# The expert stage of a two-layer latent/context block as 48 written-out steps, with a tile's sum kept in PSUM over its eight heads

## Chip, cores and metric

The kernel runs on one core of a Trainium2 chip. The metric is the device time of one execution in microseconds, the median of three runs. The profile is of one further execution on the same program.

## What is computed

Two layers work on 256 latent tokens and 256 context tokens of width 1024, in float32. Layer 0 mixes by attention, layer 1 by gated linear attention. After each mixer comes a feed-forward part with product keys, and the change concerns that part alone. Layer 0 applies it to all 512 tokens (four tiles of 128), layer 1 to the latent 256 (two tiles).

```python
def peer_ffn(h, w_query, sub_keys, u, v):
    q = (t @ w_query).reshape(n_tok, PEER_HEADS, 2, PEER_HALF)      # 8 heads, halves of 128
    s = jnp.einsum('thpd,hpnd->thpn', q, sub_keys)                  # 128 scores per half
    s_top, i_top = lax.top_k(s, PEER_TOPK)                          # 16 of each half
    cand_s = s_top[:, :, 0, :, None] + s_top[:, :, 1, None, :]      # 256 sums
    best_s, best_pos = lax.top_k(cand_s, PEER_TOPK)                 # 16 experts
    experts = jnp.take_along_axis(cand_i, best_pos, axis=-1)
    gates = jax.nn.softmax(best_s, axis=-1)
    act = gelu(einsum('td,thkd->thk', tb, take(u, eb)))             # rows of u: 16384 x 1024
    return einsum('thk,thkd->td', gb * act, take(v, eb))            # rows of v: 16384 x 1024
```

So each token of a tile needs, for each of 8 heads, 16 rows of `u` and 16 rows of `v`, of 4 KB each, picked by its own indices.

## The kernel before

Each engine has its own program, and semaphores alone order them. Outside the expert stage: modulation vectors, attention (or the gated mixer), `mix_out` with the output projection, the residual and the norm of the next part, which leaves `ffn_in` (tokens by width) and, through `turn_tile` on PE and a copy on ACT, its transpose `ffn_inT`.

The expert stage of a layer goes head by head, and within a head tile by tile: a step is one head of one tile, 32 steps in layer 0 and 16 in layer 1. The steps are numbered g throughout, and `par` is the parity of the tile. The first and the last head are written out and the heads between run in a loop on each engine (`Fori`), whose semaphore targets are computed in registers. The parts of a step:

- **Query and scores** (PE L660, L684, L691; ACT L991, L996, L1001). PE multiplies a tile's `ffn_inT` by the head's query weights (1 MB, two slots in the third slot of the weight ring, loaded by SP, L795 to L819) into bank 4, turns the product into bank 5 and multiplies it by the keys into bank 6 or 7; ACT copies each out. This runs two steps ahead of the step's gathers, between combines.
- **Routing** (DVE L1506 to L1547): `route_half` twice, `route_sums`, `route_best`, `route_experts`. It finds the 16 experts and writes `idx_u`. It is spread over the dots of the step before.
- **Gathers** (POOL L1144, L1153): an indirect DMA brings 128 rows of 4 KB, one for each token. Step g issues, in turn, the 16 u gathers of g and the 16 v gathers of g - 1, each kind into a ring of 8 slots, after waits on `u_free` and `v_free`. The v gathers read `idx_v`, a copy that DVE makes (L1594). Ahead of each gather stands `hold`, a semaphore increment (L342).
- **Dots** (DVE L1576): `tensor_tensor_reduce` of a u slot with `ffn_in`, which frees the slot.
- **Weights** (ACT L1009, L1015, L1019; DVE L1549): exponentials, gelu, their product, and for each of the 16 picks a diagonal matrix `diag` (four buffers).
- **Combine** (PE L674): `diag` times a v slot, summed in two banks over the 16 picks; banks 0 and 1 or 2 and 3 by `par`. This frees the v slot.
- **Residual** (DVE L1557, `add_y`): two banks are multiplied by the gate (L1564) and added to `xs` (L1566), once for each step.

The order on each engine is that of the code. On PE, combines 0 to 3 of the step before come first, then a query product, combines 4 to 8, the turn, 9 to 13, the scores, 14 and 15. At the start of the stage PE computes the first query product of tile 0 before it turns the last tile, because L744 calls `turn_tile` for the last tile only ahead of the second product.

POOL's gathers and the step around them:

```python
def body(g, par):
    pool.wait_ge(idx_u_ready, g + 1)
    pool.wait_ge(idx_v_ready, g)
    for k in range(TOPK):
        gather_u(g, par, k)
        gather_v(g + (-1), 1 - par, k)
```

SP's queue holds the loads of query weights, and behind layer 0's the first two blocks of `gla_w_in` for the next stage.

## Time and profile before

| | |
|---|---|
| median of three runs | 3113.81 us (3113.6 to 3114.46) |
| the profiled execution | 3129.31 us, span 3127.4 us |
| mean granted TensorE clock | 0.901 |
| busy: PE, DVE, ACT, POOL | 77%, 57%, 22%, 56% |
| DMA moved | 919.69 MB, 294 GB/s over the span |
| layer 0's expert stage, first gather to last combine | 487.4 to 1999.1 us |
| layer 1's expert stage, the same | 2351.7 to 3112.4 us |

The profile's lines name an engine, a line of the code and an operation. Busy time of POOL for a gather is the making of its transfer descriptors; the transfer itself follows and lands later. "issue" is idle time for which the profile shows no releaser. A sampling of spans is one execution, so a difference of a few tenths of a per cent between executions is not read from it.

### The profile page before, as it was taken

The numbers are of one execution on the slowest core, as the hardware profiler recorded it, in microseconds if no ns is written. First come the engines' busy times: TensorE is split into PE (matmuls) and PEld (weight loads), VectorE is DVE, ScalarE is ACT, GpSimd is POOL, SyncE is SP. The second block draws the span as 40 slices with busy tenths as digits, with TensorE's granted clock in tenths as the row PEclk, the third lists the DMA queues.
The fourth block names the chain that finished last, engine by engine and source line by source line (L and its number), as shares of the span: only waits on it lengthen the run. The fifth ranks groups of instructions, "written<-read, shape, count | busy, mean of one in ns | idle before, by whom it ended". The sixth has DMA issues, their size and how long they took to land.

```text
span 3127.4 us, 27777 instructions
## 1 busy us (share of the span) xinstructions
PE 2395.1 (77%) x6625; PEld 1121.1 (36%) x6625; DVE 1784.1 (57%) x4245; ACT 677.0 (22%) x1594; POOL 1746.6 (56%) x1575
## 2 busy tenths in 40 slices
PE   4697993777777787777777777798783777777777
PEld 0145652333333333333333332344451333333322
DVE  1416536666666666676666666303646666666663
ACT  0014521222222222222222221203121222222221
POOL 0000005777777777777677777300106777777774
PEclk9899796998989998998899999897786999999999
DMA  9921016999999999999999999523018999999997
GB/s 373 381 77 55 1 41 237 365 357 374 362 362 362 364 375 370 377 364 377 403 348 366 380 357 366 208 81 109 1 34 294 370 356 366 381 375 362 370 375 288
DMA packets 281654, 919.69 MB, mean 294 GB/s; under 512 B 27079, under 2 KB 43479, under 8 KB 280615
## 3 DMA queue, kind: packets, MB, share of 16 engines
q0 software_dynamic: 225184, 823.20, 70.2%
q1 hardware_dynamic: 56336, 95.11, 8.5%
q14 instruction: 100, 0.81, 0.1%
q8 instruction: 34, 0.56, 0.1%
HBM read 917.07 MB, written 1.15 MB: 294 GB/s over the span
## 4 chain that ended last, share of the span: by engine, by line
PE 41%; DMA 21%; issue 16%; POOL 12%; DVE 7%; ACT 2%; POOLq 0%; DVEq 0%; ACTq 0%; SPq 0%
PE bank L679 22%; DMA work<-in_peer_u,idx_u 12%; PE bank L484 7%; POOL work L1155 6%; POOL work L1148 6%; DMA work<-in_peer_v,idx_v 6%; DMA wring<-in_ada_w 4%; PE bank L666 4%; PE bank L498 3%; DVE work L1576 1%; PE bank L556 1%; PE bank L534 1%; PE bank L439 1%; PE bank L617 1%; ACT diag L1023 1%
## 5 line engine op out<-in xcount | busy, mean ns | idle before, releaser
L679 PE MATMUL bank<-work,diag 128*128 128x512 f32 x3072 | 1540.2, 645 | 567.4 <-ACT diag L1023 304.6
L1576 DVE CUSTOM_DVE_ANT_0 work<-work 128x1024 f32<-128x1024 f32 x768 | 938.7, 1225 | 669.4 <-DMA work<-in_peer_u,idx_u 638.8
L679 PEld LDWEIGHTS bank<-work,diag 128*128 128x128 f32 x3072 | 591.1, 203 | 1432.1 <-issue 942.3
L1155 POOL DMA_INDIRECT work<-in_peer_v,idx_v x768 | 891.5, 1161 | 243.2 <-issue 193.5
L1148 POOL DMA_INDIRECT work<-in_peer_u,idx_u x768 | 825.9, 1075 | 288.8 <-issue 213.6
L1023 ACT ACTIVATE diag<-cst,mod_rows 128x128 f32<-128x128 f32 x768 | 292.1, 398 | 1147.3 <-PE bank L679 860.1
L484 PE MATMUL bank<-wring,work 128*128 128x512 f32 (+1 forms) x544 | 217.8, 564 | 2.2 <-ACT work L860 2.2
L1101 POOL DMA_DIRECT2D mod_rows<-mod_dram x7 | 3.9, 552 | 317.7 <-PE bank L544 235.6
L666 PE MATMUL bank<-wring,work 128*128 (+1 forms) x768 | 173.8, 379 | 1.8 <-ACT work L860 1.7
L666 PEld LDWEIGHTS bank<-wring,work 128*128 128x128 f32 x768 | 145.4, 190 | 39.9 <-issue 21.6
L484 PEld LDWEIGHTS bank<-wring,work 128*128 128x128 f32 x544 | 101.3, 197 | 118.3 <-issue 118.3
L1135 POOL TENSOR_TENSOR mod_rows<-mod_rows,work 128x1024 f32<-128x1024 f32 x2 | 5.2, 2613 | 219.6 <-DVE mod_rows L1482 219.6
L439 PE MATMUL bank<-wring,work 128*32 128x512 f32 x384 | 63.9, 779 | 60.4 <-DMA wring<-in_ada_w 60.4
L1564 DVE TENSOR_TENSOR bank<-bank,gate_rows 128x512 f32<-128x512 f32 x96 | 66.9, 697 | 54.0 <-PE bank L679 52.4
L498 PE MATMUL bank<-wring,work 128*128 128x512 f32 x192 | 85.6, 605 | 2.1 <-ACT work L860 1.1
L1198 POOL DMA_DIRECT2D mod_dram<-work x2 | 1.1, 535 | 147.3 <-DVEq L1279 147.3
L1406 DVE MEMSET work<- 128x512 f32 x1 | 0.5, 485 | 138.6 <-ACTq L349 138.6
L556 PE MATMUL bank<-work 128*128 128x64 f32 x384 | 65.0, 316 | 16.0 <-ACT work L923 15.9
L556 PEld LDWEIGHTS bank<-work 128*128 128x128 f32 x384 | 60.6, 234 | 23.9 <-issue 23.7
L1268 DVE COPY work<-bank 128x512 f32<-128x512 f32 x24 | 16.6, 691 | 91.2 <-PE bank L439 90.3
L1566 DVE TENSOR_TENSOR xs<-xs,bank 128x512 f32<-128x512 f32 x96 | 65.9, 687 | 3.3
L993 ACT ACTIVATE work<-bank 128x256 f32<-128x256 f32 x48 | 18.4, 384 | 213.6 <-PE bank L666 213.6
(183 smaller groups left out, 1796.6 us busy)
## 6 DMA issues: line engine op xcount, KB each, us to landing
wring<-in_ada_w SPq DMA_DIRECT2D x24, 2048.0 KB, 14.2
wring<-in_peer_wq SPq DMA_DIRECT2D x16, 1024.0 KB, 12.3
work<-in_peer_u,idx_u POOLq DMA_INDIRECT x768, 6.2
work<-in_peer_v,idx_v POOLq DMA_INDIRECT x768, 6.3
wring<-in_gla_w_in SPq DMA_DIRECT2D x6, 2048.0 KB, 8.7
mod_rows<-mod_dram POOLq DMA_DIRECT2D x7, 1024.0 KB, 5.4
wring<-in_attn_w_in SPq DMA_DIRECT2D x3, 2048.0 KB, 9.6
wring<-in_attn_w_out SPq DMA_DIRECT2D x2, 2048.0 KB, 7.9
```

The costliest lines, as they stand in the source:

```text
L439: mm = pe.matmul(b[c0:c0 + COL_GROUP, :], cond_wide[:, k, :], w[:, k, :], start=(k < GROUPS), stop=(k >= KC - GROUPS), tile_position=(0, c0))
L484: mm = pe.matmul(b[:, 0:cols], src[:, k, t * P:(t + 1) * P], w[:, k, 0:cols], start=(k == 0), stop=(k == KC - 1))
L498: mm = pe.matmul(b[:, :], srcT[:, k, t * P:(t + 1) * P], w[n][:, k, :], start=(k == 0), stop=(k == KC - 1))
L556: mm = pe.matmul(b[:, 0:HEAD_DIM], probsT[:, m % PROB_BUFS, k * P:(k + 1) * P], proj[:, TILES - nk + k, vcol:vcol + HEAD_DIM], start=(k == ...
L666: mm = pe.matmul(bank[4][:, 0:2 * P], ffn_inT[:, k, tile * P:(tile + 1) * P], w if isinstance(slot, int) else w.rearrange("p a n -> p (a n)"),
L679: mm = pe.matmul(bank[2 * par + half][:, :], diag[:, k % DIAGS, :], v_rows[:, k % RING, half * WBLK:(half + 1) * WBLK], start=(k == 0), st ...
L1023: act.activation(diag[:, k % DIAGS, :], ident, ACT.Copy, scale=pick_weight[:, par, k:k + 1]).then_inc(diag_ready, 1)
L1148: pool.indirect_dma_start(u_rows[:, k % RING, :], None, expert_u, bass.IndirectOffsetOnAxis(idx_u[:, par, k:k + 1], 0)).then_inc(u_in[k % ...
L1155: pool.indirect_dma_start(v_rows[:, k % RING, :], None, expert_v, bass.IndirectOffsetOnAxis(idx_v[:, par, k:k + 1], 0)).then_inc(v_in[k % ...
L1564: link(dve.tensor_tensor(b[:, :], b[:, :], gate_rows[:, tile // LAT_TILES, cols], ALU.mult))
L1566: ins = dve.tensor_tensor(rows, rows, b[:, :], ALU.add)
L1576: dve.tensor_tensor_reduce(u_rows[:, k % RING, :], u_rows[:, k % RING, :], ffn_in[:, t, :], 1.0, 0.0, ALU.mult, ALU.add, act_raw[:, par, k ...
```

## The change

The expert stage is written out in full, as 48 steps in three phases: (layer 0, tiles 2 and 3), (layer 0, tiles 0 and 1), (layer 1, tiles 0 and 1). In a phase the eight heads of its first tile come first, then the eight heads of the second. Therefore

- a tile's combines of all eight heads are summed in its two banks, started once and stopped once, and `add_y` runs once for each tile, six times instead of 48;
- the query, scores and routing of a head of the first tile are done two steps ahead of it (`ahead`), and those of the second tile, right after, seven steps ahead (`beside`); a step so has two, one or no routing. PE and ACT handle them in bank 4 alone. Indices and best sums are kept for 32 steps (`KEPT`), so that `idx_v` and its copy fall away;
- each phase loads its eight heads' query weights, into four slots: 24 loads instead of 16. Two of the slots lie in slot 1 of the weight ring, so SP waits for that slot's readers (`out` weights before, `gla_in` block 0 behind);
- every wait is on a constant, and `hold` is gone;
- at the start of the stage the last tile is turned before the first query, and two heads are routed before the first dot.

The diff, cut to its core:

```diff
+PHASES = ((0, (2, 3)), (0, (0, 1)), (1, (0, 1)))
+PHASE_STEPS = 2 * PEER_HEADS
+QSLOTS = 4
+KEPT = 32
...
+        def routed_in(f, i):
+            ahead = []
+            if i + 2 < PEER_HEADS:
+                ahead.append((f, 0, i + 2))
+            if i >= PHASE_STEPS - 2 and f + 1 < len(PHASES) and PHASES[f + 1][0] == PHASES[f][0]:
+                ahead.append((f + 1, 0, i + 2 - PHASE_STEPS))
+            beside = [(f, 1, i - 1)] if 1 <= i <= PEER_HEADS else []
+            return ahead, beside
...
@@ PE
+            def combine(g, k):
+                f, s, head = step_of(g)
+                n = g * TOPK + k
+                first, last = head + k == 0, (head, k) == (PEER_HEADS - 1, TOPK - 1)
+                if first and f:
+                    pe.wait_ge(y_free, 2 * (f - 1) + s + 1)
+                pe.wait_ge(v_in[n % RING], 16 * (n // RING + 1))
+                pe.wait_ge(diag_ready, n + 1)
+                for half in range(2):
+                    mm = pe.matmul(bank[2 * s + half][:, :], diag[:, k % DIAGS, :],
+                                   v_rows[:, n % RING, half * WBLK:(half + 1) * WBLK],
+                                   start=first, stop=last, skip_group_check=True)
+                mm.then_inc(v_free, 1)
...
+                    for k in range(TOPK):
+                        for one in ahead:
+                            if k == 1:
+                                query_product(*one)
+                            if k == 4:
+                                query_turn(*one)
+                            if k == 7:
+                                query_scores(*one)
+                        for one in beside:
+                            if k == 8:
+                                query_product(*one)
+                            if k == 11:
+                                query_turn(*one)
+                            if k == 14:
+                                query_scores(*one)
+                        if prev or i:
+                            combine(g - 1, k)
...
@@ POOL
-                    pool.wait_ge(u_free, g * TOPK + (k + 1))
-                    hold(pool)
-                    pool.indirect_dma_start(u_rows[:, k % RING, :], None, expert_u,
-                                            bass.IndirectOffsetOnAxis(idx_u[:, par, k:k + 1], 0)
+                n = g * TOPK + k
+                if n >= RING:
+                    pool.wait_ge(u_free, n - RING + 1)
+                pool.indirect_dma_start(u_rows[:, n % RING, :], None, expert_u,
+                                        bass.IndirectOffsetOnAxis(idx[:, g % KEPT, k:k + 1], 0)
+                                        ).then_inc(u_in[n % RING], 16)
...
+                    pool.wait_ge(idx_ready, route_no[step_of(g)] + 1)
...
@@ DVE
+                if not prev:
+                    for head in range(2):
+                        for n in range(5):
+                            route_piece(n, f, 0, head)
+                    dve.wait_ge(gate_loads, (16 * 2, 16 * 5)[layer])
+                for i in range(PHASE_STEPS):
+                    g = f * PHASE_STEPS + i
+                    ahead = routed_in(f, i)[0]
+                    before = routed_in(f, i - 1)[1]
+                    for k in range(TOPK):
+                        m = g * TOPK + k
+                        if i == 9 and k == 0:
+                            add_y(f, 0)
+                        if prev and i == 1 and k == 0:
+                            add_y(f - 1, 1)
+                        dve.wait_ge(u_in[m % RING], 16 * (m // RING + 1))
+                        dve.tensor_tensor_reduce(u_rows[:, m % RING, :], u_rows[:, m % RING, :],
...
+                        if k == 1 and (prev or i):
+                            weigh(g - 1)
+                        if 2 <= k < 7:
+                            for one in before:
+                                route_piece(k - 2, *one)
+                        if 10 <= k < 15:
+                            for one in ahead:
+                                route_piece(k - 10, *one)
```

ACT's program follows PE's: the copies of `ahead` after diags 3, 6 and 9, those of `beside` after diags 10, 13 and 15, then the gate of the step, then gelu.

## Rows read from the trace of the kernel before

**Rows 1.** The page: span, busy time of engines, DMA share and rate in 40 slices.

```profile
span 3127.4 us, 27777 instructions
...
PE 2395.1 (77%) x6625; PEld 1121.1 (36%) x6625; DVE 1784.1 (57%) x4245; ACT 677.0 (22%) x1594; POOL 1746.6 (56%) x1575
...
DMA  9921016999999999999999999523018999999997
GB/s 373 381 77 55 1 41 237 365 357 374 362 362 362 364 375 370 377 364 377 403 348 366 380 357 366 208 81 109 1 34 294 370 356 366 381 375 362 370 375 288
```

**Rows 2.** The page: costliest groups; count, busy us, mean ns, idle before and releaser.

```profile
L1155 POOL DMA_INDIRECT work<-in_peer_v,idx_v x768 | 891.5, 1161 | 243.2 <-issue 193.5
L1148 POOL DMA_INDIRECT work<-in_peer_u,idx_u x768 | 825.9, 1075 | 288.8 <-issue 213.6
...
L1564 DVE TENSOR_TENSOR bank<-bank,gate_rows 128x512 f32<-128x512 f32 x96 | 66.9, 697 | 54.0 <-PE bank L679 52.4
...
L1566 DVE TENSOR_TENSOR xs<-xs,bank 128x512 f32<-128x512 f32 x96 | 65.9, 687 | 3.3
```

**Rows 3.** Views of tiles idx_u and idx_v: duration ns min/median/max, first and last start.

```profile
L1148 POOL DMA_INDIRECT work<-in_peer_u,idx_u x768: 934/941/1995, 487.4 to 3075.0; - x192
...
L1594 DVE COPY idx_v<-idx_u x48: 168/170/171, 514.6 to 3070.0; 128x16 uint32<-128x16 uint32 x48
...
L1155 POOL DMA_INDIRECT work<-in_peer_v,idx_v x768: 934/1000/1991, 522.1 to 3099.8; - x192
```

**Rows 4.** Timeline, layer 0: start us, duration us, engine, what, [idle before].

```profile
1010.72 1.22 DVE L1576 CUSTOM_DVE_ANT_0 work<-work 128x1024 f32<-128x1024 f32 x1
...
1011.11 1.65 POOL L1155 DMA_INDIRECT work<-in_peer_v,idx_v  x1 [0.30 <-PE bank L679]
...
1011.87 0.08 DVE L1576 DVE_READ_ACCUMULATOR2_ANT mod_rows<- 128x1 f32 x1
...
1017.83 0.69 DVE L1566 TENSOR_TENSOR xs<-xs,bank 128x512 f32<-128x512 f32 x1
...
1018.28 0.94 POOL L1155 DMA_INDIRECT work<-in_peer_v,idx_v  x1 [0.30 <-issue]
```

**Rows 5.** Windows: us, busy of PE, PEld, DVE, ACT, POOL, clock, DMA share, GB/s.

```profile
540.00:1970.00 1430.00, 1103.80 (x2605) 492.63 (x2605) 941.46 (x2239) 309.15 (x727) 1105.51 (x983) 0.93 0.98 368
...
1487.00:1535.00 48.00, 33.44 (x76) 15.05 (x75) 27.22 (x67) 9.27 (x22) 32.62 (x30) 0.88 1.03 405
```

**Rows 6.** Waits (us, times, longest), and two POOL rows of the timeline.

```profile
POOL work L1155 <- issue: 193.5, 617, 2.7
...
POOL work L1148 <- DVE idx_u L1540: 46.1, 13, 10.4
...
1502.53 1.23 POOL L1148 DMA_INDIRECT work<-in_peer_u,idx_u  x1 [6.85 <-PE bank L679]
...
1981.02 0.94 POOL L1155 DMA_INDIRECT work<-in_peer_v,idx_v  x1 [0.78 <-PE bank L679]
```

**Rows 7.** Timeline, where layer 0's expert stage starts, and the same gap in layer 1.

```profile
469.16 3.69 PE L666 MATMUL bank<-wring,work 128*128 128x256 f32 x16
...
472.90 1.22 DVE L1300 TENSOR_TENSOR work<-work,mod_rows 128x1024 f32<-128x1024 f32 x1
...
475.51 0.30 DVE L1497 MAX8 mod_rows<-work 128x8 f32<-128x128 f32 x1 [1.39 <-ACT work L1006]
...
486.05 0.17 DVE L1540 CAST idx_u<-mod_rows 128x16 uint32<-128x16 f32 x1
...
520.66 1.11 POOL L1148 DMA_INDIRECT work<-in_peer_u,idx_u  x1 [10.44 <-DVE idx_u L1540]
...
2384.73 1.10 POOL L1148 DMA_INDIRECT work<-in_peer_u,idx_u  x1 [10.43 <-DVE idx_u L1540]
```

**Rows 8.** The page: DMA issues; count, KB each, median us from issue to landing.

```profile
wring<-in_peer_wq SPq DMA_DIRECT2D x16, 1024.0 KB, 12.3
work<-in_peer_u,idx_u POOLq DMA_INDIRECT x768, 6.2
```

More of the change, by code:

```diff
@@ L263, in build @@
         dve_step = sem("dve_step")
-        held = sem("held")
         act_step = sem("act_step")
@@ L337, in link @@
                 self.eng.wait_ge(self.done, self.base + self.n)
-        def hold(eng):
-            eng.sem_inc(held, 1)
         stage_count = {}
@@ L739, in experts, with experts_start @@
+            def experts_start(layer, tiles):
                 for n in range(2):
@@ L1066, in program, with experts_start @@
+            def experts_start(layer, tiles):
+                turn_tile(f"fT{layer}", ffn_inT, tiles - 1)
             def program():
```

515 lines of the change are left out of this document (215 added, 300 removed).

## The prediction

> **What bounds the kernel now.** I read the page's busy line and slices first. The expert stages are slices 6 to 24 and 30 to 39, where the DMA line stands at 9 and the rate near 365 GB/s while no engine's share is near 10 tenths [rows 1]. So the first suspect is the DMA system, and the reader should see why it is not the one that sets the pace. The grouped lines say what a step is made of: 768 gathers of u rows and 768 of v rows, each 128 rows of 4 KB, issued by POOL, whose busy time is 891.5 + 825.9 = 1717.4 us; the idle time ahead of them is 243.2 + 288.8 = 532.0 us [rows 2]. Together 2249 us for 48 steps: 46.9 us a step, which is the whole stage. The idle time is nearly all "issue": the timeline shows 0.30 us ahead of every gather [rows 4], whatever precedes it. POOL is therefore back to back, and each gather costs its own duration plus 0.30 us.
>
> That duration has a floor. The views of the two index tiles give a least of 934 and a median of 941 ns for u gathers, 1000 for v, and a most of 1995 [rows 3]. The timeline shows what stretches them [rows 4]: the gather at 1011.11 starts while DVE's dot product (1010.72, 1.22 us) runs, and ends 0.8 us after the dot's last piece (1011.87 + 0.08), at 1.65 us; the gather at 1018.28 starts inside an L1566 addition and takes 0.94. A dot in progress holds the gather up, an addition to xs does not. The excess over the floor is 1717.4 - 1536 x 0.941 = 272 us in all, 5.7 us a step. A step is thus 32 x (0.94 + 0.30) = 39.8 us of floor, 5.7 of hold-ups, and the rest real waits.
>
> Is DMA bound at the same time? In the stretch 1487 to 1535, where the weights of the next stage are loaded beside the gathers, it moved 405 GB/s against 368 over the stage, with the same full share [rows 5]. There is about a tenth of room; "share 0.98" is packets in flight, not a ceiling. PE works 1103.8 of 1430 us and DVE 941.5 [rows 5]: neither is bound.
>
> The Trainium skill, SBUF — State Buffer, section "Who interferes with whom", says a VectorE instruction with two SBUF inputs contends with a GpSimd instruction that reads SBUF, and that the second to issue blocks fully. The trace agrees: the dot reads two SBUF tiles (1.65 us gather), the L1566 addition reads SBUF and PSUM (0.94 us gather). It speaks against the change's most visible saving, as taking such additions away frees no gather.
>
> **Part by part.**
> *Residual additions (add_y).* 96 + 96 operations, 66.9 + 65.9 us [rows 2], become 24, so 116 us of DVE time go. DVE is covered: it works two thirds of the stage, and waits for landings. What it saves on the path is zero; its DVE time is room for the next part. At the stage's end one pair of halves follows the last PE work both before and after: zero. The new waits in it stand ahead of dot 0 of step 9 of each phase (and of step 1 of the second): DVE waits for PE's last combine of the tile, some 2 us, then adds for 2.8; queued behind it are dots, and behind those POOL, with 8 slots of 2.8 us each. Cover 22 us less 6.2 of landing [rows 8]: zero.
>
> *Waits of POOL.* Idle 532.0 us less 1536 x 0.305 = 468.5 leaves 63.5 us of true waits. Of these 10.1 + 10.1 are the second steps' starts, counted below [rows 7]. Routing now runs two steps ahead of its gathers, and idx_v with its own wait is gone. POOL's wait for idx_u is 46.1 us in 13 waits [rows 6], some 26 us outside the two starts, less the 0.30 floor of each: 22 us. The rest are short waits for slots. I keep 6.5 us at 1502.53, a wait for slots while weights of the next stage load, which still happens, and 5 us at the two ends, where POOL waits on PE's combines (0.78 at 1981.02, four such, and as much again in layer 1) [rows 6]. So 63.5 - 20.2 - 6.5 - 5 = 32 us, of which I take **-31**. Nothing follows late behind it: u slots free well ahead, and v slots need combine k at about 12 + 2k us of a step for a gather at 23 + 2.8k.
>
> *Gathers held up.* The idx_v copy (0.17 us, 48 times) [rows 3] lengthens a hold-up when a gather is waiting behind the dot before it: at most 8 us. DVE routes nothing in steps 10 to 13 of a phase, nor in 14 and 15 of the last two: 16 steps whose dots run on landings alone. It routes twice in steps 2 to 5: 12 crowded steps. A routing takes DVE 475.51 to 486.22, 10.7 us [rows 7]. A double step holds 16 x 1.22 [rows 4] + 2 x 10.7 + 0.5 = 41.4 us of DVE, under the 45 of a step, so no dot falls behind by more than one or two slots. Between no hold-up at all in the light steps (16 x 5.7 = -91) and twice as many in the double ones (12 x 5.7 = +68), the two about cancel; I take **-12**, the copies and a little for dots no longer bunched behind add_y. This term is the least known.
>
> *Starts.* PE and ACT now turn the last tile before the first query product. Before, that product ran at 469.16, ahead of DVE's last modulation (472.90 + 1.22); afterwards it is at about 476 [rows 7], so the first gather is 6.9 us later in layer 0, and similarly 6 in layer 1. DVE routes two heads before any dot: POOL issues 8 gathers, then waits for dots starting some 10.7 us after the first routing. The first indices come at 486.2 + 6.9 = 493.1, the second at 503.9, gather 8 behind the first dot at 505.2, eight more at 1.5 each: step 1 at 517 instead of 520.66 [rows 7]. That is -3.5 twice. PE's first combines then stand behind an early product (3.69 us) with v slots just filling: +2 twice. Net **-3**.
>
> *Query weights.* Each phase reads its eight heads' weights: 24 loads of 1 MB, not 16. A load landed in 12.3 us [rows 8], is asked for half a step (some 23 us) before its product, and 8 MB more at 405 GB/s is 20 us of DMA time against room of a tenth of 2200 us. I charge **+3** for gathers landing late. The second product in a step costs PE about 5 us (3.69 and its turns), in cover: PE would be busy 41 of 45 us.
>
> *Written out.* Register waits and loop branches go. POOL's gaps are 0.30 us in the straight code at the start and in the loop alike, hence zero; straight code is fetched, bounds in the rivals. PE's additions over eight heads in one bank are the same matmuls: zero.
>
> **Sum.** -31 - 12 - 3 + 3 = -43 us. The profiled execution took 3129.31 us (span 3127.4), so 3086; the runs' median, 3113.81, is 15.5 below it, and the same 43 off it gives **3071 us**.
>
> **Rivals.**
> (A) *DMA is the bound, 0.06.* For it: share 0.98 throughout [rows 5]. Then POOL's waits only let the queue drain and their removal buys nothing: 3110 to 3114, or 3120 with 20 us of extra weights. Against: 405 GB/s [rows 5]. The Trainium skill, DMA: Bandwidth & Descriptors, section "Where 436 GB/s comes from", puts the HBM side at about 358 GB/s as what binds an HBM to SBUF transfer; by that rule the stage at 368 would be at its end and this rival would win. The trace disagrees, at 405.
>
> (B) *Code fetch, 0.05.* POOL's code grows to some 3800 instructions; were each block of them to stall it 2.1 to 2.7 us, some fifteen times, 35 us of the gain go: 3106 to 3112. For it: POOL's longest gap ahead of a v gather that nothing released is 2.7 us [rows 6], and such gaps stand where its loops begin and end. Against: the first four steps are straight code in the kernel before, and the waits of 63.5 us in all leave no room for one such gap per block there.
>
> (C) *Slower: the crowded steps, 0.11.* In the 12 double steps dots run back to back and a gather finds one in progress more often, costing it some 0.7 to 0.8 us (1.65 against 0.94) [rows 4]. Today 272/(1536 x 0.75) = 24% of gathers are held up. Those steps hold 384 gathers, 288 us if all are; the forecast's 43 us are gone from a share of 39%, and at 50% the kernel is 32 us slower than before: 3146.
>
> (D) *More, 0.08.* The light steps lose most hold-ups, or part of the 0.30 us was the semaphore increment ahead of each gather: half of 16 x 5.7 = 91 more, 3026, and lower if gaps shrink, until DMA at 405 binds.
>
> **How the numbers follow.** Forecast 0.70, D 0.08, A and B 0.11 together, C 0.11. Range 3035 to 3113: low end, -36 more of held-up gathers; high end, A and B. Left out are C and most of D. A measurement of this kernel can tell about 0.2% (6 us) from no change: faster 0.78, same 0.11, slower 0.11.
>
> **What would show it.** POOL's waits on routing gone, outside the starts; gap still 0.30; the mean of a gather (now 1161 and 1075 ns [rows 2]) about 1110; additions 24; DVE waiting for landings still; rate up to about 373 GB/s. Wrong if the mean gather rises above 1150 (C), if POOL waits for slots by hundreds of us (A), or shows periodic gaps of 2 us (B).

## Result and profile after

The kernel after takes **2990.99 us** (2988.08 to 3001.39), the one before 3113.7 beside it: ratio 0.9613 [0.9582, 0.9645], 123 us less where 43 were forecast. A second set of runs, in a later batch, gave 0.9544 [0.9478, 0.961]; one of its four runs (3002.26 us, the profiled one) counts as slow, and the ratio and the median of 2976.13 us are those of the other three. The profiled execution took 2989.58 us, span 2987.7, which is 139.7 below the span of [rows 1] (the kernel before was profiled in an execution 15.6 us above its median, so this is more than the 123 us between the medians). The page of the kernel after:

```profile
span 2987.7 us, 22514 instructions
...
PE 2377.0 (80%) x6625; PEld 1130.7 (38%) x6625; DVE 1672.9 (56%) x4029; ACT 680.6 (23%) x1598; POOL 1636.7 (55%) x1575
...
GB/s 369 384 116 58 1 43 151 380 404 406 403 392 398 409 409 378 386 404 388 396 383 406 409 409 409 196 84 115 0 37 246 383 407 392 386 382 409 409 409 279
...
L1155 POOL DMA_INDIRECT work<-in_peer_v,work x768 | 807.1, 1051 | 251.3 <-issue 182.2
L1146 POOL DMA_INDIRECT work<-in_peer_u,work x768 | 800.5, 1042 | 234.2 <-issue 234.2
...
wring<-in_peer_wq SPq DMA_DIRECT2D x24, 1024.0 KB, 15.9
work<-in_peer_u,work POOLq DMA_INDIRECT x768, 7.4
```

Against [rows 2]: the gathers' busy time fell from 1717.4 to 807.1 + 800.5 = 1607.6 us (-109.8), their idle time from 532.0 to 485.5 (-46.5). The stages so lost 156.3 us. Some 16.6 came back around them: the first gather starts at 497.3 instead of 487.4 (+9.9), the gap from layer 0's last gather to layer 1's first is 5.9 longer, and the tail 0.8. 156.3 - 16.6 = 139.7, the whole difference.

The 9.9 and 5.9 also hold how long the stages ahead happened to take in these two executions. Counted from the end of the last modulation, the first gather comes 22.0 us behind it instead of 13.2 in layer 0, and 22.1 instead of 14.0 in layer 1: 8.8 and 8.1 us are the change's own. In layer 0 (start, duration, engine, what, [idle before]; the window has the columns of [rows 5]):

```profile
474.03 1.23 DVE L1291 TENSOR_TENSOR work<-work,mod_rows 128x1024 f32<-128x1024 f32 x1
478.44 5.57 PE L686 MATMUL bank<-wring,work 128*128 128x256 f32 x16 [0.99 <-ACT work L861]
497.27 1.01 POOL L1146 DMA_INDIRECT work<-in_peer_u,work  x1 [0.30 <-issue]
...
478.44:484.01 5.57, 5.57 (x16) 4.26 (x16) 0.00 (x0) 0.00 (x0) 0.00 (x0) 0.66 0.19 71
```

The first query product, which took 3.69 us in the kernel before at a granted clock of 1.00 (share of full speed), takes 5.57 us here at 0.66, a mix of the two levels of 1.2 and 2.4 GHz. PE had stood idle for 5.33 us ahead of the turning of the last tile and for 0.99 us ahead of the product.

Call **held-up time** the busy time of both gather groups less 1536 x 0.941: 272 us before, 162 after. Counted step by step in the trace (what each gather takes over 0.938 us) it isn't even. The 16 steps in which DVE routes nothing (10 to 13 of the first phase, 10 to 15 of the two others) hold 21 us, 1.3 a step; the 12 double steps 53, 4.4 a step; the other 20, 94, 4.7. Before, a step held 5.8 on average (3.2 to 8.2, without the first and the last), and none between them was as quiet as these 16.

The timeline of the kernel after, in a step without routing, and then in a double step (start, duration, engine, what, [idle before]):

```profile
1008.99 0.94 POOL L1155 DMA_INDIRECT work<-in_peer_v,work  x1 [0.30 <-issue]
1009.20 1.22 DVE L1585 CUSTOM_DVE_ANT_0 work<-work 128x1024 f32<-128x1024 f32 x1 [1.31 <-DMA work<-in_peer_u,work]
...
1010.23 1.00 POOL L1146 DMA_INDIRECT work<-in_peer_u,work  x1 [0.30 <-issue]
...
1011.53 0.94 POOL L1155 DMA_INDIRECT work<-in_peer_v,work  x1 [0.30 <-issue]
1011.77 1.23 DVE L1585 CUSTOM_DVE_ANT_0 work<-work 128x1024 f32<-128x1024 f32 x1 [1.34 <-DMA work<-in_peer_u,work]
1012.77 1.03 POOL L1146 DMA_INDIRECT work<-in_peer_u,work  x1 [0.31 <-issue]
...
1014.11 0.94 POOL L1155 DMA_INDIRECT work<-in_peer_v,work  x1 [0.30 <-issue]
```

```profile
653.94 1.22 DVE L1585 CUSTOM_DVE_ANT_0 work<-work 128x1024 f32<-128x1024 f32 x1
654.67 1.31 POOL L1146 DMA_INDIRECT work<-in_peer_u,work  x1 [0.31 <-issue]
...
656.09 1.23 DVE L1585 CUSTOM_DVE_ANT_0 work<-work 128x1024 f32<-128x1024 f32 x1 [0.49 <-DMA work<-in_peer_u,work]
656.28 1.85 POOL L1155 DMA_INDIRECT work<-in_peer_v,work  x1 [0.30 <-issue]
```

Every held-up gather has the same end: that of the dot plus 0.81 us. 1010.42 + 0.81 = 1011.23 for the one at 1010.23 (1.00), 655.16 + 0.81 = 655.97 for the one at 654.67 (1.31), 657.32 + 0.81 = 658.13 for the one at 656.28 (1.85). In the whole trace this fits, within 0.06 us, 670 of the 676 gathers longer than 0.96 us, and 646 of 653 before. The other way round nothing is held: a dot that begins inside a gather's span takes 1.22 or 1.23 us like any other (1009.20 in the gather of 1008.99, 1011.77 in that of 1011.53), and the gather it begins in takes 0.94. The prediction's "second to issue blocks fully" holds for gathers alone. So what a dot costs depends on **how long before or after a gather's start it begins**. A gather that starts x us after the dot's start is held 1.22 - x + 0.81 - 0.94 = 1.09 - x. A dot 0.2 us behind a gather's start meets the next one at x = 1.04 and costs 0.05; a dot just ahead of a gather costs about 1. In the first fence each dot lies 0.21 to 0.24 us behind a v gather, and two gathers take 2.56 us.

The windows of the kernel after (the columns of [rows 5]), for the stage and for a stretch without routing:

```profile
540.00:1880.00 1340.00, 1097.98 (x2622) 500.15 (x2621) 863.56 (x2073) 312.86 (x738) 1029.38 (x988) 0.93 1.02 399
920.00:1120.00 200.00, 158.78 (x324) 63.01 (x325) 97.11 (x167) 45.29 (x103) 152.53 (x156) 0.92 1.03 409
```

### The profile page after: what moved, and what is told of

Same layout as the page of the kernel before. It is cut to its first block, busy times and chain, and to the rows that moved or that the text cites. A ratio compares the mean times of both kernels' runs of the same rounds, so it can differ in the third digit from the quotient of the medians.

```text
span 2987.7 us, 22514 instructions
## 1 busy us (share of the span) xinstructions
PE 2377.0 (80%) x6625; PEld 1130.7 (38%) x6625; DVE 1672.9 (56%) x4029; ACT 680.6 (23%) x1598; POOL 1636.7 (55%) x1575
## 4 chain that ended last, share of the span: by engine, by line
PE 36%; POOL 26%; DMA 19%; issue 11%; DVE 6%; ACT 2%; SPq 0%; DVEq 0%; ACTq 0%; POOLq 0%
PE bank L719 15%; POOL work L1146 13%; POOL work L1155 13%; DMA work<-in_peer_u,work 8%; PE bank L506 7%; DMA work<-in_peer_v,work 7%; DMA wring<-in_ada_w 4%; PE bank L686 4%; PE bank L520 3%; PE bank L578 1%; PE bank L639 1%; PE bank L556 1%; PE bank L461 1%; DVE work L1585 1%; DVE work L1360 0%
## 5 line engine op out<-in xcount | busy, mean ns | idle before, releaser
L719 PE MATMUL bank<-work,diag 128*128 128x512 f32 x3072 | 1511.7, 637 | 430.7 <-ACT diag L1022 268.2
L1155 POOL DMA_INDIRECT work<-in_peer_v,work x768 | 807.1, 1051 | 251.3 <-issue 182.2
L1146 POOL DMA_INDIRECT work<-in_peer_u,work x768 | 800.5, 1042 | 234.2 <-issue 234.2
L686 PE MATMUL bank<-wring,work 128*128 128x256 f32 x768 | 194.2, 411 | 4.2 <-ACT work L1004 2.3
L686 PEld LDWEIGHTS bank<-wring,work 128*128 128x128 f32 x768 | 162.5, 212 | 58.6 <-issue 35.5
L506 PEld LDWEIGHTS bank<-wring,work 128*128 128x128 f32 x544 | 100.7, 196 | 116.9 <-issue 116.9
L578 PE MATMUL bank<-work 128*128 128x64 f32 x384 | 65.1, 316 | 16.0 <-ACT work L924 15.9
L1259 DVE COPY work<-bank 128x512 f32<-128x512 f32 x24 | 16.6, 692 | 91.8 <-PE bank L461 90.9
L1585 DVE DVE_READ_ACCUMULATOR2_ANT mod_rows<- 128x1 f32 x768 | 63.3, 82 | 0.0
## 6 DMA issues: line engine op xcount, KB each, us to landing
wring<-in_peer_wq SPq DMA_DIRECT2D x24, 1024.0 KB, 15.9
```

Source lines behind the costliest of these rows:

```text
L506: mm = pe.matmul(b[:, 0:cols], src[:, k, t * P:(t + 1) * P], w[:, k, 0:cols], start=(k == 0), stop=(k == KC - 1))
L578: mm = pe.matmul(b[:, 0:HEAD_DIM], probsT[:, m % PROB_BUFS, k * P:(k + 1) * P], proj[:, TILES - nk + k, vcol:vcol + HEAD_DIM], start=(k == ...
L686: mm = pe.matmul(b[:, 0:2 * P], ffn_inT[:, k, tile * P:(tile + 1) * P], query_w(n)[:, k, :], start=(k == 0), stop=(k == KC - 1))
L719: mm = pe.matmul(bank[2 * s + half][:, :], diag[:, k % DIAGS, :], v_rows[:, n % RING, half * WBLK:(half + 1) * WBLK], start=first, stop=la ...
L1146: pool.indirect_dma_start(u_rows[:, n % RING, :], None, expert_u, bass.IndirectOffsetOnAxis(idx[:, g % KEPT, k:k + 1], 0)).then_inc(u_in[n ...
L1155: pool.indirect_dma_start(v_rows[:, n % RING, :], None, expert_v, bass.IndirectOffsetOnAxis(idx[:, g % KEPT, k:k + 1], 0)).then_inc(v_in[n ...
```

## Experiments

Each kernel ran beside the kernel before on the same chip; the latter's medians lay between 3103 and 3121 us, so the ratios are the scale. The kernel after twice gave ratios 0.007 apart, and less than some 20 us between two kernels is not read from the medians alone. "Held" is the held-up time, "idle" the idle time ahead of the gathers, both of the profiled execution. Five kernels leave out part of what is computed: e2 (routing), e4 and e17 (the additions), e14 (query weights) and e20 (the dots).

| kernel | median us | ratio to before [interval] | held | idle |
|---|---|---|---|---|
| before | 3113.7 | 1 | 272 | 532 |
| after | 2991.0 | 0.9613 [0.9582, 0.9645] | 162 | 486 |
| after, again | 2976.1 | 0.9544 [0.9478, 0.961] | 162 | 483 |
| e1 after + additions | 3025.5 | 0.9706 [0.9654, 0.9758] | 203 | 481 |
| e4 before, no additions | 3114.9 | 1.0 [0.997, 1.0031] | 247 | 544 |
| e2 after, no routing | 2951.8 | 0.9478 [0.944, 0.9515] | 151 | 482 |
| e3 after, routing everywhere | 3012.6 | 0.9676 [0.9635, 0.9716] | 196 | 476 |
| e5 before, grouped | 3087.2 | 0.9909 [0.9878, 0.994] | 272 | 495 |
| e17 before, grouped, no additions | 3054.7 | 0.9816 [0.9771, 0.9861] | 240 | 492 |
| e6 after + increments | 3044.9 | 0.9767 [0.9718, 0.9816] | 221 | 481 |
| e16 increments on DVE | 3046.8 | 0.9754 [0.9704, 0.9804] | 232 | 480 |
| e15 increments on POOL | 2975.4 | 0.954 [0.9485, 0.9596] | 156 | 482 |
| e21 increments + additions | 3058.4 | 0.9813 [0.9768, 0.9859] | 228 | 483 |
| e12 after, counted | 2991.6 | 0.9611 [0.9517, 0.9705] | 167 | 483 |
| e13 counted, filler | 3072.8 | 0.9864 [0.9779, 0.9948] | 240 | 487 |
| e14 small query loads | 2986.0 | 0.9607 [0.9531, 0.9683] | 162 | 483 |
| e20 no dots | 2942.9 | 0.9437 [0.9382, 0.9492] | 5 | 595 |
| e9 short pieces | 2969.3 | 0.9515 [0.9466, 0.9564] | 135 | 485 |
| e11 short pieces, counted | 2990.0 | 0.9609 [0.9536, 0.9682] | 153 | 491 |
| e10 short pieces, first query | 2943.5 | 0.9453 [0.9416, 0.949] | 132 | 486 |

### The kernel after again

> The kernel after, unchanged, as the yardstick for the kernels that run beside it on this chip. All theories: near 2990 us; what is looked at is whether the steps that are calm (held-up time of gathers 1.2 us a step) and those that are not (4 to 6 us) are the same steps as in the first profile. Theory 1 (calm goes with steps in which DVE routes nothing): the same steps. Theory 4 (a dot starts when its rows land, the landing follows from when the gather was issued, and so dots and gathers settle in one of two rhythms, 2.56 us a pair or 2.76 us a pair, between which small disturbances switch them): calm steps mostly among the light ones, but not all the same.

Calm steps, those in which the gathers are held up by some 1 to 2 us in all, are the same ones (1.0 to 2.1 us in steps 10 to 14 of each phase), as both theories allow.

### The residual additions

```diff
+                        if k == 6:
+                            spare_additions()
```

> The kernel after, with the four additions per step that it took away put back on a spare bank and spare space: between dots 5 and 6 of each of the 48 steps DVE does two multiplications and two additions of 512 columns (some 2.8 us) whose results nobody uses. Theory 1 (the gain is that dots with nothing between them stay in step with the gathers, and whatever DVE does between dots knocks them out of step): each step has one such break more, costing one or two held-up gathers of 0.7 us; the 32 steps that route have breaks already and lose little, the 16 light ones lose 1 to 2 us each: +15 to +40 us against the kernel after. Theory 2 (the additions themselves were the cause, by the bunch of four dots that follows them): nearly the whole excess comes back, +80 to +110 us, in every step alike. Theory 3 (the additions and what they do to the dots cost nothing, as the forecast had it): 0 to +5 us.

In the kernel before, the four operations of `add_y` are replaced by `dve.sem_inc(y_free, 1)`:

> The kernel before with the arithmetic of add_y left out in every step (the experts' sum is not added to the residual; its waits and semaphores stay), so that DVE has 116 us less to do. Theory 1 (a break between dots costs a hold-up, and the routing pieces at five places of each step make breaks anyway): one break less of six, -10 to -40 us against the kernel before. Theory 2 (the additions are the cause): -80 to -110 us. Theory 3 (the additions are covered and harmless): 0 to -5 us.

Put back into the kernel after, the additions raise the held-up time by 41 us and the time by 30 to 50: the top of theory 1. They don't do it as theory 1 had it, though: of the 16 steps without routing 11 stay at 1.2 to 1.7 us with the additions in them, one goes to 5.2 and the four of the first phase go from 1.4 to 5.0 each; half of the 41 us lies in steps that route. The forecast's "zero" is refuted there. Taken out of the kernel before, they lower the held-up time by 25 us, idle time rises by 12, and the median doesn't move. The same 2.8 us of DVE work costs some 40 us in one surrounding and nothing that can be measured in the other.

### Routing

```diff
+                if (s, head) not in ((0, 0), (0, 1)) or f == 1:
...
+                    if n == 4:
+                        dve.tensor_copy(idx[:, g % KEPT, :], idx[:, first, :]).then_inc(idx_ready, 1)
+                    return
```

> The kernel after with the routing inside the stage left out: the heads beyond the first two of a phase use the indices and sums of its first head, with three small copies in place of some 10.7 us of DVE work per step (this leaves out part of what is computed; all gathers, dots and combines stay). Theory 1 (light steps keep dots in step with gathers): all 48 steps become light, the excess of gathers over their floor falls from 3.5 us a step to about 1.2, so -80 to -110 us against the kernel after, near 2885 to 2910 us. Theory 2 (hold-ups come with the landings of rows, not with routing): the excess stays at 3 us a step, and the time falls by less than 20 us. Theory 3 (the DMA system is the next bound, at the 405 GB/s that was seen): a step cannot fall below 16.8 MB / 409 GB/s = 41.0 us, which is where light steps stand, so the same -80 to -100 us but with the rate at 405 to 410 in every slice and true waits of POOL rising.

```diff
+                            if not ahead and not before:
+                                spare_routing(k - 10)
```

> The kernel after, with a spare routing (same operations, on constants, into scratch) at dots 10 to 14 of the 16 steps in which it routes nothing. Theory 1: those 16 steps go from 41.0 us to the 43.5 to 45 us of the steps that route once, +45 to +65 us in all. Theory 2 (what matters is the wait for scores or the register waits of the loop, not the work between dots): 0 to +10 us, since DVE has the time to spare.

Routing in the calm steps costs 34 us of held-up time and 20 to 40 of time, less than theory 1 expected. Leaving all routing out gives only 20 to 40, and held-up time stays at 151 us: its steps stand at 41 or at 44 us. (The heads that aren't routed fetch the first head's rows again; what that alone does was not tried.) Quiet on DVE alone doesn't make a step calm. Theory 1 was too simple. Of e2's dots 96% start as their rows land, so the landing itself has a phase, and where it falls late (over half of layer 1's steps, at 44 us) the dots hold gathers with no DVE work anywhere near.

### Order of the pieces in the loop

```diff
-                    if k == 5 and nxt:
+                    if k == 4 and nxt:
                         route_half(g + 1, 1 - par, 1)
...
-                    if k == 12 and nxt:
+                    if k == 7 and nxt:
                         route_experts(g + 1, 1 - par)
```

> The kernel before with its five routing pieces at dots 3, 4, 5, 6 and 7 of a step instead of 3, 5, 7, 9 and 12; nothing else moved. It does the grouping of the kernel after and an earlier end of routing alone. The forecast's reckoning: POOL's waits on routing outside the starts go (some 20 us), -15 to -25 us. Theory 5 (undisturbed runs of dots are what lets the calm rhythm settle; before, five places of each step break it): dots 8 to 15 run free in every step, -50 to -80 us against the kernel before. Theory 2 (the additions): only the waits, -15 to -25 us.

> The kernel before with its routing pieces at dots 3 to 7 and the arithmetic of add_y left out (the experts' sum is not added to the residual); its loop, its increments and its copy of the indices stay. Alone the first brought -27 us (waits) and the second 0. If the free run of dots 8 to 15 settles into the pace of the DMA system once nothing else breaks in: held-up time from 5.8 to 4 us a step or less, -60 to -100 us against the kernel before. If the increments keep the dots behind the pieces late and the 10 free dots are too few: held-up time stays above 5 us, -25 to -45 us.

Grouping alone takes 37 us of idle time (POOL's waits on routing, which the forecast had) and no held-up time, for -27 us, just over the 15 to 25 of the forecast and far from theory 5. Grouping and no additions together take 32 us of held-up time as well, for -57, though 27 and 0 were measured singly: disturbances overlap, and the second pays only when the first is gone. The 57 us lie between the two expectations; the held-up time, 5.0 us a step, is where the second had it. The increments are still in this kernel.

### The increments around the waits

```diff
+                hold(dve)
                 link(dve.max(values[:, 0:8], src))
+                hold(dve)
                 dve.max_index(at_u[:, 0:8], values[:, 0:8], src)
...
+                hold(pool)
                 pool.indirect_dma_start(u_rows[:, n % RING, :], None, expert_u,
```

> The kernel after with the semaphore increments put back that the loop of the kernel before issued on POOL and DVE around its waits (on a semaphore that nobody waits for). The forecast: the 0.30 us ahead of each gather is there with and without them, so 0 to +3 us. Rival (D's second half: the increments were part of what the loop cost): +15 to +40 us, with a longer gap ahead of the gathers.

> The kernel after with the increments put back on DVE alone (four in each pair of sorting pieces, three such pairs a routing). In the run with all increments the gathers started with the same gap, but dots behind routing pieces started later against the gathers: 36% of them over 0.8 us behind a gather's start, 6% without. Phase theory: each increment stretches a piece by some 0.1 us and so shifts the dot behind it; this run shows most of the 60 us, +35 to +60 us against the kernel after. Rival (POOL's own queue is what they slow): 0 to +10 us.

> The kernel after with the increments put back on POOL alone, one ahead of each gather. Phase theory: 0 to +10 us, since the gap ahead of a gather stays 0.30 us. Rival (POOL's queue): +35 to +60 us.

> The kernel after with all increments and four spare additions a step. If the two causes add up: 35 to 40 and 60 make +95 us, near 3080, and the held-up time of the gathers rises from 3.5 to 5.5 us a step, nearly the 5.8 of the kernel before; what is left to the kernel before is POOL's waits on routing. If they overlap (a disturbed step stays disturbed, whatever disturbs it): +60 to +75 us.

This is the largest miss of both the forecast and the rival. The increments cost some 70 us against the kernel after beside them (0.9767 and 0.9544, or 3044.9 and 2976.1 us), with 59 us more held-up time and no longer gap ahead of the gathers, and e16 and e15 place all of it on DVE. How increments that take 0.1 us each get there shows in the timelines, DVE's rows of the kernel after, then those of e16, and then POOL's of e16 in the same stretch:

```profile
651.09 1.23 DVE L1585 CUSTOM_DVE_ANT_0 work<-work 128x1024 f32<-128x1024 f32 x1
...
652.24 0.29 DVE L1487 MAX8 mod_rows<-work 128x8 f32<-128x128 f32 x1
652.56 0.09 DVE L1488 MATCH_VALUE_LOAD picks_u<-mod_rows,work 128x8 f32 x1
...
653.94 1.22 DVE L1585 CUSTOM_DVE_ANT_0 work<-work 128x1024 f32<-128x1024 f32 x1
```

```profile
657.96 1.22 DVE L1595 CUSTOM_DVE_ANT_0 work<-work 128x1024 f32<-128x1024 f32 x1
...
659.11 0.29 DVE L1494 MAX8 mod_rows<-work 128x8 f32<-128x128 f32 x1
659.54 0.09 DVE L1496 MATCH_VALUE_LOAD picks_u<-mod_rows,work 128x8 f32 x1
659.62 0.28 DVE L1496 FIND_INDEX8 picks_u<-mod_rows,work 128x8 uint32<-128x128 f32 x1
...
660.30 0.29 DVE L1499 MAX8 mod_rows<-mod_rows 128x8 f32<-128x128 f32 x1
660.74 0.09 DVE L1501 MATCH_VALUE_LOAD picks_u<-mod_rows 128x8 f32 x1
660.82 0.28 DVE L1501 FIND_INDEX8 picks_u<-mod_rows 128x8 uint32<-128x128 f32 x1
661.14 1.23 DVE L1595 CUSTOM_DVE_ANT_0 work<-work 128x1024 f32<-128x1024 f32 x1
```

```profile
658.35 1.64 POOL L1161 DMA_INDIRECT work<-in_peer_v,work  x1 [0.30 <-issue]
660.29 0.94 POOL L1152 DMA_INDIRECT work<-in_peer_u,work  x1 [0.30 <-issue]
661.53 1.64 POOL L1161 DMA_INDIRECT work<-in_peer_v,work  x1 [0.30 <-PE bank L725]
```

Behind a MAX8 the next operation starts 0.14 or 0.15 us after its end here and 0.03 us in the kernel after, and the same distance opens ahead of the second MAX8: three of the four increments of a sorting show, with 0.11 us each, and the first, right behind a dot, doesn't. So from dot to dot there are 3.18 us here and 2.85 in the kernel after, with the same operations. The dot at 661.14 starts 0.39 us ahead of a gather, which it holds up by 0.70 us; in the kernel after the dot at 653.94 lay 0.73 us ahead of one and cost 0.37. Of the dots that start late (behind other DVE work, not on a landing), 35% start 0.8 to 1.3 us behind a gather's start in e16, 6% in the kernel after and 7% in e15. In the kernel before, which has the increments, it is 32%. With the additions as well (e21) the held-up time is no higher than with the increments alone (228 against 232 and 221), and by the ratios it is 62 to 84 us slower than the kernel after, taken from its two: nearer the second expectation, with causes that overlap almost wholly.

### A count of gathers as a pace

```diff
+                pool.sem_inc(pace, 1)
...
+                        dve.wait_ge(pace, min(m + 5, (2 * PHASE_STEPS * TOPK, STEPS * TOPK)[layer]))
+                        link(dve.memset(bank[5][:, 0:192], 0.0))
```

The last line stands only in the second kernel, and with 64 columns in some places in the third.

> The kernel after with one thing added: POOL counts a semaphore up behind each u gather, and dot n also waits for the count of u gather n + 4, which ends some 10 us after gather n was issued, when its rows have landed. So dots start just ahead of the v gather that follows. The runs so far give a rule: a gather that starts while a dot runs ends 0.81 us after the dot's end. Phase theory (what a dot costs is its place against the gathers, and nothing else): a dot that starts some 0.2 us ahead of a gather holds it 1.22 - 0.2 + 0.81 - 0.94 = 0.9 us, so 16 x 0.9 = 14 us of held-up time a step where the dots keep to the count, against 3.5 now: +200 to +500 us for the same work. Rival (held-up time follows from how much DVE does or from the DMA system): 0 to +40 us.

> The same as the kernel whose dots start just ahead of a gather, with a filler of 128 by 192 columns of zeros written to a spare bank between the count and the dot, so that the dot starts just behind the start of the v gather instead of ahead of it; routing pieces of up to 3 us are where they were. Phase theory: held-up time falls to 1 to 2 us a step where no routing piece makes a dot late, and dots that are late still hold gathers: -20 to -70 us against the kernel after. If the filler is too short (the dot starts ahead of the gather), the time goes up by hundreds of us as in the other kernel. Rival: +20 to +40 us, since DVE has 768 more instructions and waits.

> The kernel with the routing in twelve short pieces, each dot also waiting for the count of u gather n + 4 and for a filler of 192 columns (64 where a longer piece went before), so that every dot starts just behind the start of a gather, whatever the landings do, those beside the loads of query weights included. Phase theory: all steps become calm, held-up time 1 to 2 us a step instead of 2.9, near 41 to 41.5 us a step: -40 to -80 us against the kernel with short pieces alone, near 2890 to 2930. Rival (while query weights load, the DMA system itself holds the gathers back): the steps beside the loads stay near 44 us, and less than 20 us is won.

The count didn't do its work. POOL's counter runs ahead of its gathers: in e12's trace the increment written behind a u gather comes 0.3 to 16 us before that gather's span begins, 8.8 at the median. So it ended the wait of only 5 of e12's 768 dots, and the 200 to 500 us expected of e12 did not come; nothing about the phase follows from that. What e13 does test is the filler: some 0.25 us before every dot (which starts 0.36 us behind its landing, against 0.02 in the kernel after) raises held-up time by 78 us and the time by 81 against e12 beside it, where 20 to 70 less were expected. In the steps that route, held-up time went from 4 or 5 us to 7; in those that don't, it stayed at 1.2. Undisturbed dots come back to the same place by themselves, 0.2 us behind a gather's start, even with the filler. e11, the short pieces (below) with count and filler, came out slower than they are alone (0.9609 against 0.9515) where 40 to 80 us less were expected, and tells no more.

### Query weights

```diff
+                    some = slice(0, 1 if n % PEER_HEADS + (n // PEER_HEADS) % 2 * 4 >= QSLOTS else KC)
+                    sp.dma_start(query_w(n)[:, some, :], src[:, some, :]).then_inc(query_in[n % QSLOTS], 16)
```

> The kernel after with the 16 loads of query weights that fall into the expert stages cut to one eighth (128 KB instead of 1 MB; the other seven eighths of those weights are left out, so the products use what was there before). The forecast's price: +3 us for 8 loads, so this gives back 5 to 10 us at most. Phase theory: without routing, the steps beside such a load stood at 44 us and the others at 41, so a load shifts the landings and with them the dots, 3 us each time: -30 to -50 us against the kernel after, in just those steps.

Held-up time and ratio stay (162 us; 0.9607 beside e12's 0.9611), which leaves room for the forecast's +3; the 30 to 50 us of the phase theory don't come, so the loads are not what puts e2's steps at 44 us.

### The floor

```diff
-                        dve.tensor_tensor_reduce(u_rows[:, m % RING, :], u_rows[:, m % RING, :],
...
+                        dve.tensor_copy(act_raw[:, g % 2, k:k + 1], u_rows[:, m % RING, 0:1]).then_inc(u_free, 1)
```

> The kernel after with each dot product replaced by a copy of one column (the products of u rows with the token's row are left out; all gathers, waits and combines stay), so that nothing holds a gather. If the calm rhythm of 1.28 us a gather (409 GB/s) is the pace of the DMA system: steps stay at 41.0 us, the gathers' waits for slots grow by what the holds leave, and landings get later until slots run out, near 2870. If it is only POOL's floor and a last 0.06 us of hold: steps fall to 32 x 1.243 = 39.8 us and the rate rises to 422 GB/s, near 2820.

The page of the kernel without dots, its waits of POOL (us, times, longest) and the same 200 us as above:

```profile
GB/s 369 389 106 77 1 44 124 407 404 406 405 404 409 410 409 409 403 405 403 409 409 406 409 409 406 181 86 116 1 29 238 405 406 407 409 409 409 409 409 265
...
L1146 POOL DMA_INDIRECT work<-in_peer_u,work x768 | 726.5, 946 | 236.4 <-issue 184.8
L1155 POOL DMA_INDIRECT work<-in_peer_v,work x768 | 723.6, 942 | 359.0 <-issue 198.3
```

```profile
POOL work L1155 <- PE bank L719: 160.3, 147, 5.2
```

```profile
920.00:1120.00 200.00, 160.67 (x336) 61.76 (x335) 16.91 (x106) 45.18 (x105) 144.58 (x155) 0.96 1.03 409
...
work<-in_peer_u,work POOLq DMA_INDIRECT x768, 14.9
```

Nothing holds a gather (942 and 946 ns), and yet the stretch still moves 409 GB/s, and rows land 14.9 us after their issue instead of 7.4: POOL now waits for slots instead. The calm steps stay at 41.1 us on average (8 of 14 at 40.9 to 41.0), so the first expectation holds in its mechanism. Its time, near 2870, does not: the 30 steps between took 42.9 us on average instead of 41.0, at the same pace, which query weights share. A gather is 512 KB, and 512 KB at 409 GB/s is 1.28 us, just half of the calm pair's 2.56. **The calm steps run at the pace of the DMA system.** PE is no rival for it, busy 160.67 of the 200 us at a granted clock of 0.96. In the stages of the two profiles the gathers lose 157.5 us of held-up time and gain 109.9 of idle, so the whole held-up time is worth only 48 us, since a POOL that is not held runs into that pace.

The Trainium skill, DMA: Bandwidth & Descriptors, section "Measured (HBM→SBUF, 128 partitions, SWDGE, issued from GpSimd)", gives 425 GB/s for a single core with its pair idle, at 16 MB a transfer. The 409 here, with rows of 4 KB, stand 4% below. The 358 weighed ahead of the result is what the same section of that page of the Trainium skill gives for each core when both of a pair stream; this kernel runs on one core, and its 409 decide against it here.

### Short pieces, and the first query

```diff
+                        if (g, k) in slots:
+                            n, one = slots[g, k]
+                            route_piece(n, *one)
```

`slots` gives each of the 12 pieces of a routing a dot of its own, and the first three heads of a tile are routed ahead.

> The kernel after with the routing cut into twelve pieces of at most some 1.2 us, each put between two dots, in the same order of heads and spread over all the steps, so that the total of DVE work is the same but no stretch between two dots is longer than the 1.3 us in which DVE would be idle. Theory 1 (a long piece knocks the dots out of step with the gathers): nearly all steps become calm, held-up time 1 to 2 us a step, -50 to -90 us against the kernel after. Theory 4 (two rhythms, switched by small disturbances, and without any routing the kernel gained only 40 us): at most what leaving the routing out gave, -10 to -40 us, or nothing if a short piece disturbs as a long one does. Theory 5 (long undisturbed runs of dots are what settles the calm rhythm): pieces everywhere break every run, 0 to +40 us.

```diff
+                query_product(f, 0, 0)
+                query_turn(f, 0, 0)
+                query_scores(f, 0, 0)
                 turn_tile(f"fT{layer}", ffn_in, tiles - 1)
```

> The kernel with the routing in twelve short pieces, and the first head's query product, its turn and its scores ahead of the turning of the last tile in both layers, as the kernel before had it. The first gather of the kernel after came 9.9 us later than before (497.3 against 487.4), for which the product behind the last tile is the reason I give. If so, the first gather comes 5 to 7 us earlier in each layer, and since the steps behind it are set by gathers and the DMA system alone, the time falls by 8 to 13 us against the version with short pieces: near 2957, a ratio of 0.947 to 0.949. Rival (two heads are routed ahead of the first dot anyway, and the DMA system takes up the lead): 0 to -3 us.

With short pieces held-up time falls to 135 us, 2.9 a step and not the 1 to 2 of theory 1, and the ratio from 0.9544 to 0.9515 beside it, 7 to 9 us: near theory 4, and within the spread. With the first query as well the ratio is 0.9453 [0.9416, 0.949], **2943.5 us**, the best version: clear of the kernel after in its first measurement, while the interval of the second (from 0.9478) still touches it. The last modulation and the first gather of e9, then of e10:

```profile
479.32 1.22 DVE L1338 TENSOR_TENSOR work<-work,mod_rows 128x1024 f32<-128x1024 f32 x1
502.69 1.01 POOL L1193 DMA_INDIRECT work<-in_peer_u,work  x1 [0.31 <-issue]
...
478.91 1.22 DVE L1347 TENSOR_TENSOR work<-work,mod_rows 128x1024 f32<-128x1024 f32 x1
493.28 1.01 POOL L1202 DMA_INDIRECT work<-in_peer_u,work  x1 [0.30 <-issue]
```

From the end of the one to the start of the other there are 22.1 us in e9 and 13.2 in e10, and in layer 1 22.4 and 13.1: 9.0 and 9.3 us, more than the 5 to 7 expected in each layer. The steps behind the first gathers are as long as in e9 (2062.9 us in the two stages against 2064.9), so the edit is worth some 18 us. The absolute start of a first gather shows little by itself: among the kernels with the same code ahead of it as the kernel after it lies between 482.2 and 506.9.

## Why the prediction was wrong

- **What bounds the kernel**: right. POOL issues back to back with 0.30 us between, in both kernels, and what holds a gather is a dot (646 of 653).
- **DMA**: "there is about a tenth of room" was right in size (409 against 368), but the ceiling was not used as a term. It is what e20 runs into. Rival (A) named the limit that comes next, at the wrong rate; the rate rose to 399 GB/s over layer 0's stage where the forecast had up to about 373.
- **Waits of POOL**, -31: idle time fell by 46.5; less the 20.2 of the two starts that is 26. Right to 5 us, and the gap of 0.30 stayed.
- **Starts**, -3: +9.9, +5.9 and +0.8 around the stages less the 20.2 inside them is -3.6, and with the change's own 8.8 and 8.1 it is -3.3. The number is near by luck: the first gathers came 2 us later than reckoned (6.9 and 6), as the product ahead of them took 5.57 us and not 3.69, and the second step began 1.9 and 1.4 us later than before, not 3.5 earlier, as the first step's gathers were held up by 6.5 and 7.0 us (1.7 and 3.2 before), which the account books below.
- **Query weights**, +3: e14 shows no difference that can be measured. The load's landing went from 12.3 to 15.9 us, and no query product waited for it.
- **Residual additions**, "what it saves on the path is zero": true of the additions' own effect on a gather, wrong for the kernel after. e1 shows 41 us of held-up time, through the dots that they displace; taking them away from the kernel before alone saves nothing that can be measured (e4).
- **Written out**, "hence zero" for the increments: wrong. e6 and e16 show 59 and 70 us of held-up time, and some 70 us of time. The sentence looked at POOL's gap alone and forgot the four increments in each sorting of DVE's routing.
- **Gathers held up**, -12: this is the term that failed most; it measured -110. "No hold-up at all in the light steps ... and twice as many in the double ones, the two about cancel" went wrong on its second half: the light steps gave -71 (16 x 4.4), near their bound of -91, the double steps, expected up to +68, gave -16, and the 20 others, for which nothing was charged, -22. Hold-ups were reckoned by how full DVE is. They follow from where a dot starts against a gather, which the prediction had in its hands: it read off [rows 4] that the gather ends 0.8 us after the dot, and didn't carry that on to what shifts a dot. So the mean gather took 1.05 us and not the forecast's 1.11.

With -110 in place of -12 and nothing for the loads, the sum is -26 - 110 - 4 = -140, the spans' difference. Rival (D) had the mechanism's first half (the light steps) and looked for the increments on POOL, where e15 finds nothing; (C) is refuted by the double steps, which hold less than before; (B) by the gaps.

What is shown: the 0.81 us rule, that the loss runs through the dots' phase (the starts of a dot against the gathers; e13, e16), that increments and additions each bring back part of it, the pace of 409 GB/s. The parts overlap, so the -110 us can't be divided among them. What is argued only: why undisturbed dots settle 0.2 us behind a gather. A dot that comes later holds the next gather and so lets the landings catch up; one that comes earlier holds nothing, and POOL, at 1.24 us a gather, gains on a DMA system that needs 1.28 until the landings come later again. e13's and e20's calm steps fit that. Why landings in some steps of e2 stay at the dearer place wasn't settled.

## What to carry to other kernels

Where one engine's instruction holds up another's, don't price the conflict by busy shares: measure the rule between the two spans (here: end of the dot + 0.81 us) and ask of each edit which starts it shifts, even by 0.1 us. Small disturbances overlap, so one tried alone in a disturbed kernel can look worthless; take them away together, or add them singly to the calm one. And find the next floor (here the kernel without dots, 48 us away) before working on the hold-ups.

## What the hardware showed that was not expected

- A gather that starts less than 1.09 us after a dot's start ends 0.81 us after the dot: up to 1.09 us of loss, which a shift of a few tenths moves. A dot that starts inside a gather's span is not held (1.22 us).
- A semaphore increment between two DVE operations widens their distance from 0.03 to 0.14 or 0.15 us, and on POOL, ahead of a gather, it costs nothing (gap 0.30, e15).
- A semaphore increment behind an indirect DMA on POOL is no mark of that DMA's end: in e12 it came 0.3 to 16 us before the gather's span began.
- Indirect DMAs of 128 rows of 4 KB reach 409 GB/s on one core, and no slice (75 us) of any profile went above 410.
